# Two of the modulation sums moved from the second block into the attention layers, with the order of steps around them

## What was changed

Pairs 6 and 7 (the shift of layer 1) are summed in the two attention layers, as a third group of each (`MOD_LAYER` is now the first three groups). Each layer has 16 DVE sums, 16 loads and one `modulation_columns` with one vector more; the second block has 32 sums and 32 loads fewer and two `modulation_columns` fewer. The sums that are left in the second block are dealt out anew (`mod_some` for `mod_most`, none at the convolution, none beside the output product of the even mixer). In the attention layers `modulation_columns(l, 0)` goes ahead of the turn of k, four slots of the head stand later among the turns, ACT rounds one slot between the turns in place of four ahead of them, and the second evacuation of the heads goes from `h == 3` to `h == 4`.

```diff
-MOD_BLOCK1 = [(0, True), (2, True), (1, True), (3, True)]
-MOD_BLOCK2 = [(8, False), (9, False), (6, False), (4, False), (5, False), (7, False), (10, False), (11, False)]
+MOD_BLOCK1 = [(0, True), (2, True), (6, False), (1, True), (3, True), (7, False)]
+MOD_BLOCK2 = [(8, False), (9, False), (4, False), (5, False), (10, False), (11, False)]
-MOD_LAYER = sum(MOD_OPS[0:2])
+MOD_LAYER = sum(MOD_OPS[0:3])
@@ ScalarE, attention layer @@
-                hi(4)
                 for i, (a, n) in enumerate(LAT_KT):
-                    if i == 1:
-                        hi()
+                    hi()
                     turn(("lat", l, i), kts(lxh, a, n), [gcols[:, l, KT + a + j:KT + a + j + 1] for j in range(n)])
                 stats_act_root(act, rstd2, e0 + 1)
-                hi()
+                hi(3)
                 probs(0)
...
-                    if h == 3:
+                    if h == 4:
                         evac_in(5, GA + 16, ACT.Silu)
@@ VectorE, attention layer @@
-                mods = iter([(1, o, True) for o in range(2 * KT)])
+                mods = iter([(1, o, True) for o in range(2 * KT)] + [(2, o, False) for o in range(KT)])
...
-                lo()
+                mod_columns(dve, 3 * l, 8 * l, False, [(0, 1, 0), (1, 0, 0)])
                 copy_turned(("k", l, 0), (kaT, krT))
                 copy_turned(("qa", l, 0), qaT[:, 0:2, :], AD ** -0.5)
                 lo()
-                mod_columns(dve, 2 * l, 8 * l, False, [(0, 1, 0), (1, 0, 0)])
...
                 copy_turned(("qa", l, 2), qaT[:, 4:6, :], AD ** -0.5)
                 lo()
+                mod()
                 copy_turned(("qa", l, 3), qaT[:, 6:8, :], AD ** -0.5)
                 turn(("lat", l, 0), kts(lxh, 0), kts(lxl, 0), True)
                 lo()
                 mod()
...
                 scores(0)
+                lo()
                 mod()
                 lo()
-                mod()
...
-                    if n == 8:
-                        mod_columns(dve, 2 * l + 1, 8 * l + KT, True, [(0, 1, 0), (1, 0, 0)])
-                    if n < 4:
-                        mod()
+                    if n == 6:
+                        mod_columns(dve, 3 * l + 1, 8 * l + KT, True, [(0, 1, 0), (1, 0, 0)])
+                    if n not in (4, 5):
+                        mod(2 if n in (7, 11, 15, 16) else 1)
                 assert next(mods, None) is None
+                mod_columns(dve, 3 * l + 2, 8 * l, False, [(0, 2, 1)])
@@ VectorE, second block @@
-            split_pairs(dve, split_lo, R_LAT0 + R_KV, 1, None, beside=lambda i, n: mod_most(52, n))
+            split_pairs(dve, split_lo, R_LAT0 + R_KV, 1, None, beside=lambda i, n: mod_some(48, n))
             gates_to_rows(2)
-            mod_columns(dve, 6, 0, False, [(0, 2, 1)])
...
-                if n in (5, 8, 11, 14):
-                    mod_next(76 + (n - 5) // 3)
...
-            split_pairs(dve, split_lo, R_OUTE0, R_OUT // 2, evac_residual(0), turn=turn_y, beside=mod_oute)
-            mod_columns(dve, 7, 8, False, [(1, 2, 1)])
+            split_pairs(dve, split_lo, R_OUTE0, R_OUT // 2, evac_residual(0), turn=turn_y)
@@ TensorE, attention layer @@
                 for p in range(SLOTS, GA + 2):
                     step(p)
+                modulation_columns(l, 0, (0, 1))
                 pe.wait_ge(psum_free, G0 + R_QKV + 2)
...
                 turn_qa(0)
                 step(GA + 2)
-                modulation_columns(l, 0, (0, 1))
-                step(GA + 3)
                 turn_qa(1)
                 turn_qa(2)
-                step(GA + 4)
+                step(GA + 3)
                 turn_qa(3)
                 turn_lat(0)
-                step(GA + 5)
+                step(GA + 4)
                 turn_lat(1)
                 turn_lat(2)
+                step(GA + 5)
                 step(GA + 6)
...
                     if n in (6, 8, 10, 12):
                         turn_x(l + 1, (n - 6) // 2)
+                modulation_columns(l, 2, (0,))
@@ TensorE, second block @@
             low_rank(2)
             low_rank_ready(2)
-            modulation_columns(0, 6, (0,))
-            pe.wait_ge(mod_cols, MOD_COLS[7])
...
             product_pairs(pe, R_OUTE0 + 2, G_BLOCK1 + R_KV + R_EVEN + 2, 1)
-            modulation_columns(0, 9, (1,))
```

More of the change, by code:

```diff
@@ L556, in mod_op @@
             w = 1 - o % 2 if both else half
-            unit = KT * (2 * l + i) + n
+            unit = KT * (3 * l + i) + n
             block, acc, col = mstage[:, unit % MOD_UNITS, :], macc[:, w, :], scols[:, 1 - o % 2 if both else 0, n:n + 1]
@@ L561, in mod_op @@
             if n == 0:
-                if i in (9, 10):
+                if i < 10:
+                    dve.wait_ge(mod_summed, 3 * l + i + (1 if i <= 6 else 0))
+                else:
                     dve.wait_ge(once("gt_ready"), 4)
-                else:
-                    dve.wait_ge(mod_summed, 2 * l + i + 1 if i < 5 else i if i < 9 else 9)
                 nc.vector.tensor_scalar(acc, block, col, None, ALU.mult).then_inc(mod_sum, 1)
@@ L997, in _ @@
             layer_norm_act(0, 2 * DEPTH + 2)
+            act.wait_ge(mod_cols, MOD_COLS)
             act.dma_start(ar(8192, 3, 512), A["windows"]).then_inc(once("windows"), 16)
             act.dma_start(ar(10240, D), A["pool_scale"][0, :].partition_broadcast(P)).then_inc(once("pool_row"), 16)
[L1002 to L1007, removed]
+            split_pairs(act, split_hi, R_ODD0, 2, evac_to(0, 1024, 2048), turn=lambda m: turn_modulated(m, 2))
             split_pairs(act, split_hi, R_ODD0 + 4, 2, evac_to(4096, 1024, 2048))
@@ L1299, in _ @@
                 mod_ctx(n - 4)
-            mod_columns(dve, 4, KT, True, [(0, 2, 1)])
+            mod_columns(dve, 6, KT, True, [(0, 2, 1)])
             for n in range(8):
@@ L1303, in _ @@
                 mod_next(24 + n)
[L1304 removed]
+            mod_columns(dve, 7, KT + 8, True, [(1, 2, 1)])
             LA = ar(8192, TT, D)
@@ L1415, in _ @@
             split_step(dve, split_lo, R_G, HEAD_STEPS * GH + 3)
-            split_pairs(dve, split_lo, R_G + BESIDE, 1, None, beside=lambda i, n: mod_most(64, n))
+            split_pairs(dve, split_lo, R_G + BESIDE, 1, None, beside=lambda i, n: mod_some(56, n))
             Y = ar(8192, TT, D)
@@ L1512, in turn_y @@
                     dve.wait_ge(once("x_back"), 16)
-            def mod_oute(i, n):
-                c = 2 * SLOTS * i + n - 12
-                if c >= 0 and c % 5 != 4:
-                    mod_next(80 + c - c // 5)
-            split_pairs(dve, split_lo, R_OUTE0, R_OUT // 2, evac_residual(0), turn=turn_y, beside=mod_oute)
-            mod_columns(dve, 7, 8, False, [(1, 2, 1)])
+            split_pairs(dve, split_lo, R_OUTE0, R_OUT // 2, evac_residual(0), turn=turn_y)
             layer_norm_dve(0, 2 * DEPTH + 2)
@@ L1528, in turn_x1 @@
                 turn_scaled(m)
-            split_pairs(dve, split_lo, R_ODD0, 2, None, turn=turn_x1, beside=lambda i, n: mod_some(96 + 8 * i, n))
-            split_pairs(dve, split_lo, R_ODD0 + 4, 2, None, beside=lambda i, n: mod_some(112 + 8 * i, n))
+            split_pairs(dve, split_lo, R_ODD0, 2, None, turn=turn_x1, beside=lambda i, n: mod_some(64 + 8 * i, n))
+            split_pairs(dve, split_lo, R_ODD0 + 4, 2, None, beside=lambda i, n: mod_some(80 + 8 * i, n))
             Z, gate = ar(0, TT, D), ar(4096, TT, D)
@@ L1794, in modulation_gate @@
             def modulation_gate(layer):
-                pe.wait_ge(mod_sum, mod_done(0, 12 if layer else 9))
+                pe.wait_ge(mod_sum, mod_done(0, 10 + 2 * layer))
                 for c in range(4):
@@ L1799, in modulation_gate @@
                         pe.wait_ge(once("gt_done"), 4 * layer + c - 1)
-                    nc.tensor.matmul(AB[c % 2][:, :], ones[:], macc[:, (c // 2 + 1 - layer) % 2, COLS * (c % 2):COLS * (c % 2) + COLS],
+                    nc.tensor.matmul(AB[c % 2][:, :], ones[:], macc[:, c // 2, COLS * (c % 2):COLS * (c % 2) + COLS],
                                      start=True, stop=True).then_inc(once("gt_ready"), 1)
@@ L1832, in _ @@
             low_rank_ready(1)
-            modulation_columns(0, 4, (0,))
+            modulation_columns(0, 6, (0,))
             def kv_step(n):
@@ L1844, in _ @@
                 kv_step(m)
-            modulation_columns(0, 5, (1,))
-            pe.wait_ge(mod_cols, MOD_COLS[6])
+            modulation_columns(0, 7, (1,))
+            pe.wait_ge(mod_cols, MOD_COLS)
             for p in range(4):
```

18 lines of the change are left out of this document (6 added, 12 removed).

## The computation

```python
def modulation(cond, w, b, n):
    m = jax.nn.silu(cond) @ w[:, :n * D_MODEL] + b[:n * D_MODEL]
    return jnp.split(m, n, axis=-1)

def second_block(x, c, ctx, ...):
    for i in range(DEPTH):
        sh, sc, gt = modulation(c_lat, w_ada[i], b_ada[i], 3)
        u = x * (1.0 + sc) + sh
        ...                       # even mixer (i = 0) or odd mixer (i = 1); layer 0 also modulates ctx
        x = layer_norm(alpha * x + gt * y, ln_g[i], ln_b[i])
```

## The kernel as it stood

| | |
|---|---|
| three executions | 1902.51, 1905.49, 1907.66 us (median 1905.49) |
| the profiled execution | 1907.66 us, its span 1905.9 us |
| busy: PE, PEld, DVE, ACT, POOL | 1771.0, 1418.8, 1333.5, 939.7, 139.2 us |
| granted TensorE clock, mean | 0.962 of full speed |
| moved by DMA | 390.30 MB, mean 205 GB/s |

### One profiled run, no edit

The page is one execution under the profiler, slowest core; times in us unless marked ns, Lnnn a source line. Parts: engine busy times, 40 slices in busy tenths (PEclk is TensorE's granted clock), DMA queues, the critical chain, the costliest instruction groups (busy, mean ns, idle before and its releaser), DMA issues.

```text
span 1905.9 us, 22383 instructions
## 1 busy us (share of the span) xinstructions
PE 1771.0 (93%) x8116; PEld 1418.8 (74%) x8116; DVE 1333.5 (70%) x1777; ACT 939.7 (49%) x1389; POOL 139.2 (7%) x197
## 2 busy tenths in 40 slices
PE   6999999999999999999899989998989969998894
PEld 5887777878877778788577877776767758885683
DVE  4967777768677777678466688776876966664554
ACT  5546553455465634546554446555433374443334
POOL 1100000001000000011111100000100201110000
PEclk9999999999999999999799999999989979999997
DMA  8855444558654446689577733334965948882551
GB/s 274 289 195 188 164 152 154 177 173 284 216 187 155 156 149 231 214 314 321 177 230 247 275 113 119 116 111 142 333 253 189 349 162 285 290 290 86 188 179 64
DMA packets 107011, 390.30 MB, mean 205 GB/s; under 512 B 12407, under 2 KB 13183, under 8 KB 105215
## 3 DMA queue, kind: packets, MB, share of 16 engines
q1 hardware_dynamic: 75040, 268.99, 40.4%
q0 software_dynamic: 27648, 100.68, 16.9%
q10 hardware_dynamic: 4224, 19.31, 2.7%
HBM read 384.74 MB, written 4.19 MB: 204 GB/s over the span
## 4 chain that ended last, share of the span: by engine, by line
PE 79%; DVE 11%; ACT 4%; issue 3%; DMA 2%; ACTq 0%; SPq 0%; DVEq 0%
PE L L325 22%; PE L L327 21%; PE L L326 21%; PE TP L404 3%; DVE wl L278 2%; PE AB L1663 1%; DMA mstage<-in_w_mod 1%; PE AB L1592 1%; PE AB L1668 1%; PE AB L1997 1%; PE TP L1677 1%; PE AB L1667 1%; PE AB L1882 1%; PE AB L1954 1%; ACT wh L257 1%
## 5 line engine op out<-in xcount | busy, mean ns | idle before, releaser
L278 DVE TENSOR_TENSOR wl<-stage,wh 128x1024 fp32r<-128x1024 f32 x504 | 614.0, 1222 | 301.0 <-ACT wh L257 299.7
L325 PE MATMUL L<-wh,xth 128*128 128x512 f32 x1952 | 800.9, 410 | 11.2 <-issue 8.3
L257 ACT ACTIVATE wh<-stage 128x1024 fp32r<-128x1024 f32 x504 | 531.2, 1056 | 526.0 <-PE L L327 452.6
L327 PE MATMUL L<-wh,xtl 128*128 128x512 f32 x1952 | 774.6, 397 | 0.0
L326 PE MATMUL L<-wl,xth 128*128 128x512 f32 x1952 | 773.8, 396 | 0.0
L325 PEld LDWEIGHTS L<-wh,xth 128*128 128x128 f32 x1952 | 375.3, 192 | 104.2 <-issue 26.3
L327 PEld LDWEIGHTS L<-wh,xtl 128*128 128x128 f32 x1952 | 374.1, 192 | 82.3
L326 PEld LDWEIGHTS L<-wl,xth 128*128 128x128 f32 x1952 | 375.0, 192 | 76.5 <-issue 3.4
L569 DVE SCALAR_TENSOR_TENSOR macc<-mstage,scols,macc 128x1024 f32<-128x1024 f32 x240 | 307.1, 1279 | 11.4 <-DMA mstage<-in_w_mod 10.7
L593 POOL DMA_DIRECT2D mstage<-in_w_mod x192 | 138.8, 723 | 1568.0 <-DVE macc L569 966.0
L881 ACT ACTIVATE arena<-arena 128x256 f32<-128x256 f32 (+1 forms) x136 | 48.2, 425 | 63.9 <-DVE arena L1403 63.9
(11 more groups left out here) (184 smaller groups left out, 1380.8 us busy)
## 6 DMA issues: line engine op xcount, KB each, us to landing
stage<-in_w_stream SPq DMA_DIRECT2D x504, 512.0 KB, 4.4
mstage<-in_w_mod POOLq DMA_DIRECT2D x192, 512.0 KB, 6.3
X<-in_x SPq DMA_DIRECT2D x4, 512.0 KB, 8.5
arena<-in_ctx ACTq DMA_DIRECT2D x1, 2048.0 KB, 15.1
x_kept<-X ACTq DMA_DIRECT2D x1, 2048.0 KB, 10.1
X<-x_kept ACTq DMA_DIRECT2D x1, 2048.0 KB, 8.3
arena<-in_b_ada ACTq DMA_DIRECT2D x2, 1024.0 KB, 9.1
arena<-in_ln_b ACTq DMA_DIRECT2D x2, 1024.0 KB, 12.7
```

Source lines behind the costliest of these rows:

```text
L257: nc.scalar.activation(wh[:, s % SPLITS].rearrange("p a b -> p (a b)"), stage[:, s % RING, :], ACT.Copy).then_inc(hi_ready, 1)
L278: nc.vector.tensor_tensor(wl[:, s % SPLITS].rearrange("p a b -> p (a b)"), stage[:, s % RING, :], wh[:, s % SPLITS].rearrange("p a b -> p ...
L325: nc.tensor.matmul(o, xh, w[0], start=start, stop=False, skip_group_check=True)
L327: last = nc.tensor.matmul(o, xl, w[0], start=False, stop=True, skip_group_check=True)
```

## Expected

PE, 79% of the chain, was taken to bound the kernel, so edits count through its idle time and clock. 2 x (11.7 + 7.7 + 4.0) - 4.9 = +41.9 us on the median 1905.49 gave 1947.4, range 1926 to 1962.

## Timing with the edit

Slower: a run takes 2.5% more time than it did.

The changed kernel takes 1952.2 us (median of four executions, 1950.0 to 1955.6), the kernel before in the same session 1905.5 (1902.5 to 1907.7): a ratio of 1.0246, 95% interval 1.0225 to 1.0266. It is slower by 46.7 us.

What follows compares the result with a forecast made beforehand.

Steps and rivals of the forecast that it cites:

- the likeliest branch: Stalls at layer end, evacuation and head, in both layers, less the second block's gain: +41.9 us, chance 0.70.
- the rivals: Other outcomes: tail hidden 0.10, evacuation hidden 0.03, tail starved 0.12, faster 0.03, nothing 0.02.
- the starved one: Rival: full DMA in the tail delays weights too, ctx adding in layer 1; PE stalls: +56 us, 1961, chance 0.12.
- Evacuation: Second slot of head 4: PE waits 5.2 us for ACT's later evacuation, plus 2.5 at half clock: 7.7 a layer.
- point (1): Sign: PE idle some 5 us ahead of the second slot of head 4, ended by ACT L643, twice.
- Head: Layer's head: turn of lat1 waits behind ACT's rounding and DVE's work, 3.3 us, with clock 4.0 a layer.
- point (3): Sign: PE idle 2 to 3 us ahead of the transposes of lat1.
- Layer end: PE waits for the sixteenth tail sum, then column products (1.96) and transposes at low clock: 11.7 us a layer.
- Latency decides: Tail: load latency over three buffers, not DVE or volume, sets the last sum: 413.8, between 410.8 and 416.3.
- The bound by VectorE alone: Tail of layer 0: DVE's own splits, tiles, additions and sums end at 408.5; cost 6.4 us a layer.
- Second block: Its 32 freed sums are worth 0; removing modulation_columns(0, 6) and its clock fall gains 4.9 us, 2.2 at least.
- point (4): Sign: no modulation_columns ahead of the second block's heads, full clock there, that block's other idle times unchanged.

Runs made afterwards that it cites:

- e7: Changed kernel with head order and evacuation of before, third group's sums spread over heads and tail, first vector's columns at m == 5: 1906.5 us, ratio 1.0013.
- e6: Changed kernel with the loads of final_g and gla_tab issued later, in the context stage: 1949.5 us, ratio 1.0227.
- e10: Changed kernel with each block of pairs 6 and 7 loaded only to one eighth (layer 1's shift left wrong): 1941.0 us, ratio 1.0182.
- e4: Changed kernel with four buffers for the modulation units in place of three: 1943.7 us, ratio 1.0196.
- e9: Changed kernel with the head's order and the evacuation at h == 3 as before, leaving the layer-end sums and lighter second block: 1934.1 us, ratio 1.0159.
- e5: Kernel before with each attention layer's last evacuate-and-add put ahead of VectorE's last split: 1894.1 us, ratio 0.9949.
- e11: e8 with VectorE taking over the columns at m == 5 ahead of the next head's softmax: 1903.4 us, ratio 0.9987.
- e8: e7 with the early evacuation of e5 added: 1906.4 us, ratio 1.0004.

## Afterwards

### Why the prediction was right, and where it missed

The forecast was 1947.4 us and the range 1926 to 1962; 1952.2 is inside it, on the likeliest branch. None of the rivals came about, though the tail of layer 1, where PE idled 2.0 us, has a little of the starved one. By the steps:

- **Evacuation** (7.7 a layer, bounds 5.2 and 8.0): found 8.0 and 6.8. The wait is 5.34 us where 5.2 was worked out, ended by ACT L643 in both layers as point (1) wanted. The slot behind it took 5.28 us in layer 0 and 4.35 in layer 1, so the half-clock part that was taken as 2.5 was 2.6 and 1.5. The Trainium skill, "ScalarE: Activation LUTs", section "What ACT_TABLE_LOAD costs", would have a drain of about 1.4 us behind the load; here the first copy starts at 186.34, 1.30 us behind the start of a load of 1.28, and the wait has no room for it either.
- **Head** (4.0, bounds 3.3 and 5.0): the sum of the two, 7.8 for 8.0, came out by luck: each layer lies outside the bounds, 2.1 and 5.7. The wait of 2.33 us came in both layers, as point (3) has it, and a second one of 0.66 in layer 0; 3.0 where 3.3 was expected. What differs between the layers is the clock: the slot behind the column products took 3.54 us in layer 0 (5.27 before) and 4.81 in layer 1 (4.33 before), and the slot behind the wait ran at a granted clock of 1.00 in layer 0 and 0.71 in layer 1. The bounds took the fall of the clock as a yes or no for one slot, the same in both layers.
- **Layer end** (11.7, bounds 6.4 and 14.2): this is the step that was mis-sized, 34.7 us in all for 23.4; layer 0, 13.7, is inside the bounds and layer 1, 21.0, far outside. In layer 0 the wait itself was well met: last sum 12.7 us behind the last slot (413.8 less 401.1), found 13.28. What failed was the 1.96 us for the column products, taken from a row at full clock: behind 13 us of idle time they took 3.57. The trace of before has such a row too, in the context stage, and it would have been the right one, since a long wait stands ahead of it:

```profile
918.33 3.58 PE L1592 MATMUL AB<-ones,macc 128*128 128x1 f32 x16 [5.76 <-DVE macc L569]
```

 e7's row is the other half of the proof: behind 0.95 us the same sixteen instructions took 1.95. In layer 1 the wait was 20.31. The prediction worked out one tail and doubled it. It named the loads of `ctx` as a danger of its rival (starved), but not `final_g` and `gla_tab`, which ScalarE's queue issues right there; they cost some 3 to 4 us (e6, e10). The rest goes with a third group that starts late there, behind late weights; `ctx`, which the prediction had in its rival and at nothing in its sum, is the likely cause, not shown. The first slot was at half clock in both kernels, as the prediction has it, but not as long: to the next slot 4.44 us after and 5.97 before in layer 0, a difference that stands in "all else".
- **Latency decides** (the loads bound harder than VectorE): true in its order and too strong in its wording. The bound by VectorE alone, a last sum 7.4 us behind the last slot (408.5 less 401.1), is close to what e10 shows, 8.65; the stream adds 4.6 us to it, where the prediction has 5.3. A fourth buffer gives back about the stream's part and no more (3.9 us in layer 0), as e4 shows. The Trainium skill, "DMA: Bandwidth & Descriptors", section "Bandwidth", has about 358 GB/s per core from memory. The windows of the two waits lie under it, at 330 and 328 GB/s with a DMA share of 0.92 and 0.93; the 366 of the earlier trace rows, at a share of 1.00, lies above it.
- **Second block** (-4.9): found -5.6. The 8 products behind the transposes took 1.92 us where they had taken 3.38. The other idle times of that block stayed, as point (4) says, to a few tenths; where `modulation_columns(0, 9)` went, its time became idle time too (19.2 us, before 1.29 and 15.97 with 1.95 of products between). The 32 sums and loads that went were indeed worth nothing there.
- **Not in the sum**: 6.6 us net that came back, most of them in slots which happened to run at full clock where they had not before. I had no step for it. It hides part of the miss at the layer ends, by luck: without it the sum would have been off by 10 us, not by 3.

### What to carry to other kernels

With the head and the evacuation as before, the kernel with the 32 sums at the ends of the layers is 29.1 us above the kernel before (e9), and with them spread over the heads 2.9 (e7), with the number of sums, loads and bytes unchanged. Before moving work into a stretch with idle time, ask for its due time: count what the engine must do up to the instruction that the bottleneck waits for, and what its stream can deliver by then with the buffers it has; the larger of the two is the delay, and everything another queue issues in those microseconds belongs to the count. And look at what an engine does last before the bottleneck restarts: one split too early in VectorE's order was worth 9.5 us (e5), half of it by the clock.

### What the runs showed of the hardware

- A wait of PE has a second price, the clock, and it isn't proportional. Behind 0.99 us (e5) the next slot ran at full clock, behind 3.27 us at half clock, 2.5 us more in one slot; behind 2.33 us in the head the slot had a clock of 1.00 in layer 0 and of 0.71 in layer 1, where it took 3.86 us. The sixteen rows of column products took 1.95 us behind 0.95 and behind 1.87 us (e7), 3.37 behind 2.54 (e11), 2.76 behind 2.97 (e8), and 3.57 behind 13.28.
- Nor is it fixed by the wait alone. Behind the 32 rows of column products inside the layers PE did not wait at all, and the slot behind them took 5.27, 4.33, 4.33 and 4.24 us in the kernel before, and 3.54, 2.87, 4.81 and 4.44 in the changed one. The slot behind head 15 follows an idle time of 0.87 us and eight small products in both kernels. In the kernel before its window has a clock of 0.62, in the changed one 1.00 (first row before, second after):

```profile
284.50:289.00 4.50, 4.50 (x14) 3.52 (x14) 3.65 (x6) 2.89 (x6) 0.37 (x1) 0.62 0.18 46
```

```profile
295.10:298.00 2.90, 2.90 (x14) 2.33 (x14) 2.74 (x6) 1.37 (x5) 0.00 (x0) 1.00 0.00 0
```

What sets it stays open. In e9 that slot took 4.44 us in layer 0 and 2.86 in layer 1. Differences of one or two microseconds between kernels can be this and nothing else.
- The time from issue to landing of a small load goes by what is in flight beside it: 64 KB took 2.8 us beside the weights alone and 7.1 beside two more loads of 1.6 MB together, as long as 512 KB did in the same stretch (7.5).
